# Attention of one decoder layer: softmax and scores ahead of the last memory tile, heads and samples in pairs

**Trace summary.** One profiled execution on the slowest core, in us unless ns is written; L12 is line 12 of the kernel. 1 busy time (PEld: TensorE's weight loads), 2 busy tenths in 40 slices (PEclk: granted clock), 3 DMA queues, 4 the chain that ended last, 5 costly groups with the idle time before them and its releaser, 6 DMA issues.

```text
span 2557.8 us, 23579 instructions
## 1 busy us (share of the span) xinstructions
PE 2116.3 (83%) x7943; PEld 1305.6 (51%) x7943; DVE 1236.4 (48%) x2259; ACT 325.2 (13%) x806; POOL 949.7 (37%) x1050
## 2 busy tenths in 40 slices
PE   8999999879999997999927777777777777777776
PEld 6887778746587873788812222222222222232222
DVE  5103777567122001016796465564655646545445
ACT  1001111134200010002111101011011010101101
POOL 2003888360300000001375454454544544444443
PEclk9999999979999998999959999999999999999999
DMA  9443333342434459546999999999999999999997
GB/s 354 141 146 140 131 103 129 113 142 81 132 131 151 138 183 372 211 148 249 377 362 425 424 424 425 424 424 424 425 424 424 424 424 424 424 424 423 424 425 287
DMA packets 107293, 758.02 MB, mean 296 GB/s; under 512 B 12952, under 2 KB 12984, under 8 KB 17800
## 3 DMA queue, kind: packets, MB, share of 16 engines
q0 software_dynamic: 82720, 582.35, 55.3%
q1 hardware_dynamic: 24496, 174.71, 18.8%
HBM read 748.72 MB, written 12.48 MB: 298 GB/s over the span
## 4 chain that ended last, share of the span: by engine, by line
PE 45%; DMA 40%; DVE 6%; issue 4%; POOL 4%; ACT 1%; POOLq 0%; SPq 0%; DVEq 0%; ACTq 0%
PE bank L337 16%; DMA sb_ring<-in_peer_v,sb_z_t 15%; DMA sb_m_t<-in_peer_v,sb_z_t 11%; PE bank L2107 8%; DMA sb_mk_t<-in_peer_v,sb_z_t 5%; PE bank L326 5%; PE bank L688 4%; PE bank L681 4%; DMA sb_mk_t<-in_peer_u,sb_z_t 3%; DMA sb_ring<-in_peer_u,sb_z_t 2%; POOL sb_ring L1956 2%; DMA sb_ring<-in_w_z 1%; PE bank L1228 1%; DMA sb_ring<-in_mem_v 1%; POOL sb_m_t L1956 1%
## 5 line engine op out<-in xcount | busy, mean ns | idle before, releaser
L2107 PE MATMUL bank<-sb_ring,sb_con 128*128 128x512 f32 x976 | 459.1, 615 | 195.2 <-DMA sb_ring<-in_peer_v,sb_z_t 193.9
L2107 PEld LDWEIGHTS bank<-sb_ring,sb_con 128*128 128x128 f32 x976 | 179.5, 193 | 473.3 <-issue 260.7
L2071 DVE SCALAR_TENSOR_TENSOR sb_ring<-sb_ring,sb_y_t 128x2048 f32<-128x2048 f32 x108 | 246.9, 2291 | 181.7 <-DMA sb_ring<-in_peer_u,sb_z_t 179.6
L2107 PE MATMUL bank<-sb_mk_t,sb_con 128*128 128x512 f32 x488 | 227.2, 609 | 79.3 <-DMA sb_mk_t<-in_peer_v,sb_z_t 79.3
L2107 PE MATMUL bank<-sb_m_t,sb_con 128*128 128x512 f32 x488 | 225.4, 605 | 68.1 <-DMA sb_m_t<-in_peer_v,sb_z_t 68.1
L2093 ACT ACTIVATE sb_con<-sb_con,sb_h_t 128x128 f32<-128x128 f32 x240 | 95.1, 401 | 1061.8 <-PE bank L2107 988.8
L337 PE MATMUL bank<-sb_x_t,sb_ring 128*128 128x264 f32 x1024 | 228.2, 386 | 0.0
L1956 POOL DMA_INDIRECT sb_ring<-in_peer_v,sb_z_t x132 | 143.7, 1089 | 220.8 <-PE bank L2107 194.7
L337 PEld LDWEIGHTS bank<-sb_x_t,sb_ring 128*128 128x128 f32 x1024 | 194.8, 190 | 33.0
L2107 PEld LDWEIGHTS bank<-sb_mk_t,sb_con 128*128 128x128 f32 x488 | 88.4, 191 | 218.1 <-issue 107.2
L2071 DVE SCALAR_TENSOR_TENSOR sb_mk_t<-sb_mk_t,sb_y_t 128x2048 f32<-128x2048 f32 x54 | 123.8, 2293 | 142.8 <-DMA sb_mk_t<-in_peer_u,sb_z_t 142.8
(11 more groups left out here) (443 smaller groups left out, 2801.5 us busy)
## 6 DMA issues: line engine op xcount, KB each, us to landing
sb_ring<-in_w_z SPq DMA_DIRECT2D x28, 1024.0 KB, 4.9
sb_ring<-in_w_xk SPq DMA_DIRECT2D x16, 1024.0 KB, 4.9
sb_ring<-in_w_xv SPq DMA_DIRECT2D x16, 1024.0 KB, 5.2
sb_ring<-in_w_out SPq DMA_DIRECT2D x16, 1024.0 KB, 4.8
sb_ring<-in_w_xq SPq DMA_DIRECT2D x16, 1024.0 KB, 4.8
sb_ring<-in_mem_k SPq DMA_DIRECT2D x16, 1024.0 KB, 7.9
sb_ring<-in_mem_v SPq DMA_DIRECT2D x16, 1024.0 KB, 8.4
sb_ring<-in_w_xo SPq DMA_DIRECT2D x16, 1024.0 KB, 4.9
```

The source lines that it names most:

```text
L2071: dve.scalar_tensor_tensor(out=SLOT[k], in0=SLOT[k], scalar=1.0, in1=XN[blk], op0=ALU.mult, op1=ALU.mult, accum_out=ACTV[:, bass.ds(i * 4 ...
L2107: mm = pe.matmul(bank[b0 + q][:, :], lhsT=DIAG[j], rhs=SLOT[k][:, q * 512:(q + 1) * 512], start=start, stop=stop)
```

**Old kernel.**

- median of 3 runs: 2561.85 us (2560.38 to 2562.19)
- profiled execution, own time: 2559.55 us
- its span in the profile: 2557.8 us
- TensorE matmul busy: 2116.3 us (83%)
- VectorE busy: 1236.4 us (48%)
- ScalarE busy: 325.2 us (13%)
- last memory tile, start to end: 492.5 to 501.4 us
- units 0 to 31 and the samples' scores: about 501 to 633 us
- granted TensorE clock, 510 to 530 us, in slices of 10 us: 0.50, 0.50
- granted TensorE clock, 580 to 640 us: 1.00

**Task.**

```python
def compress(k, w):                      # 32 keys to one, every 16
    ...
    blocks = jnp.concatenate([ch[:, :-1], ch[:, 1:]], axis=2)
    return jnp.einsum('bnjhd,hj->bnhd', blocks, w)

def nsa_attend(q, qpos, gates, ck, cv, kb, vb, kw, vw, kwpos):
    ...
    s_c = jnp.einsum('bthgd,bnhd->bhgtn', qg, ck).astype(F32) * scale \
        - slope[:, :, None, None] * dist_c.astype(F32)
    p_c = masked_softmax(s_c, dist_c >= 0)
    o_c = jnp.einsum('bhgtn,bnhd->bthgd', p_c.astype(cv.dtype), cv)
    ...                                  # the same for selected and window keys; the gated sum

def layer_sample(...):
    kc_all = jnp.concatenate([gather_pages(pool_kc, page_table), kc], axis=1)
    ...                                  # vc, ks, vs alike; window keys from buffers
    o_a = nsa_attend(q, qpos, gates, ck, cv, kb, vb, kw_all, vw_all, kwpos)
```

**Modification.** Seven edits, all in the attention. (1) The three first steps of the compressed softmax are done for both blocks of queries, then the rest; ScalarE takes both exponentials, and the exponential of unit 0, before it copies the last memory tile. (2) The first scores come ahead of that tile on TensorE. (3) The buffers of scores become four, three of them in `s5s`, so that they don't overlap the memory input; those of turned weights become four. (4) The pages of the first two samples are fetched ahead of the memory stores. (5) The two heads of a pair are scored in alternation, on rows 0 to 63 and 64 to 127 of the array. (6) Their values are multiplied in alternation, on columns 0 to 63 and 64 to 127. (7) Samples go in the order 0, 2, 4, 6, 1, 3, 5, 7, and are scored two at a time, in alternation on two groups of 32 columns.

```diff
 def pool_front(pool):
-            pool.wait_ge(S("evac"), tiles_before["glu"])
-            pool.dma_start(A["m_k"]...), pool.dma_start(A["m_v"]...)
 def pe_by_token(pe):
+            pe.wait_ge(S("evac"), tiles_before["glu"] - 2)
+            pe_scores(pe, 0)
             pe_mem_tile(pe, ST - 1)
-            pe.wait_ge(S("evac"), tiles_before["glu"] - 2)
 def act_by_token(act):
             act_mem_tile(act, ST - 2)
-            act_mem_tile(act, ST - 1)
             for qb in range(QB):
-                act.wait_ge(S("c_d"), 9 * qb + 3)
+                act.wait_ge(S("c_d"), 3 * qb + 3)
                 act.activation(CW[qb], CW[qb], ACT.Exp, scale=SCALE).then_inc(S("c_e"), 1)
 def dve_compressed(dve):
                 do(dve.tensor_tensor(w, w, cm..., ALU.subtract))
+            for qb in range(QB):
+                ...
                 dve.wait_ge(S("c_e"), qb + 1)
 def pe_compressed(pe):
+            pe.wait_ge(S("evac"), tiles_before["glu"])
...
-        SC = [m_t[:, b * 512:(b + 1) * 512] for b in range(3)]
-        PT = [m_t[:, 1536 + b * 512:1536 + (b + 1) * 512] for b in range(3)]
+        DEEP_U = 4
+        SC = [s5s[:, 0:512], s5s[:, 512:1024], s5s[:, 1536:2048], m_t[:, 0:512]]
+        PT = [m_t[:, 512 + b * 512:1024 + b * 512] for b in range(DEEP_U)]
...
+        def pe_scores(pe, pair):
+            qb, hp, g, _, nk, _ = unit(2 * pair)
+            if pair:
+                pe.wait_ge(S("att_m"), 3 * (2 * pair - 1) + 1)
+            for a, keys in ((0, K_SEL + hp), (256, K_WIN + hp)):
+                for hh in range(2):
+                    r = slice(64 * hh, 64 * hh + 64)
+                    mm = pe.matmul(bank[hh][:, a:a + nk], lhsT=Z[r, 4 * hp + g, qb * P:(qb + 1) * P], rhs=Z[r, keys, 0:nk],
+                                   start=True, stop=True, tile_position=(64 * hh, 0))
+                    if a:
+                        mm.then_inc(S("att_s"), 1)
...
+        def pe_values(pe, pair):
+            pe.wait_ge(S("att_pt"), 2 * pair + 2)
...
             for r in range(2):
                 for k in range(n):
+                    for hh in range(2):
+                        mm = pe.matmul(out[hh], lhsT=VN[...], rhs=PT[(2 * pair + hh) % DEEP_U][...],
+                                       start=False, stop=last, tile_position=(0, 64 * hh))
...
+        SAMPLES = (0, 2, 4, 6, 1, 3, 5, 7)
+        def pe_sample_scores(pe, pair):
+            slots = [arrived(pe, "dk", 2 * pair + k) for k in range(2)]
+            pe.wait_ge(S("cmp_s"), COMPRESSED_V * (2 * pair + 2))
             for hp in range(2):
+                for a in range(3):
+                    for k in range(2):
+                        b, at = SAMPLES[2 * pair + k], slots[k] * D
+                        rows = slice(32 * (b // 2), 32 * (b // 2) + 32)
+                        ...
+                        mm = pe.matmul(out, lhsT=qs(hp, b), rhs=keys, start=first and a < 2, stop=last,
+                                       tile_position=(0, rows.start), skip_group_check=True)
+            mm.then_inc(S("dk_used"), 2)
 def pe_middle(pe):
-            pe_scores(pe, 0)
-            pe_scores(pe, 1)
             pe_compressed(pe)
-            for u in range(UNITS + 2):
-                ...
+            for pair in range(UNITS // 2 + 1):
+                if pair + 1 < UNITS // 2:
+                    pe_scores(pe, pair + 1)
+                if pair:
+                    pe_values(pe, pair - 1)
+                if pair < UNITS // 2:
+                    pe_turn(pe, 2 * pair)
+                    pe_turn(pe, 2 * pair + 1)
+                    if pair % 4 == 3:
+                        pe_sample_scores(pe, pair // 4)
 def act_middle(act):
                 act_exp(act, u)
                 if u == 0:
+                    act_mem_tile(act, ST - 1)
                     act_compressed(act)
 def pool_middle(pool):
+            pool.wait_ge(S("idx"), 3)
+            pool_key_pages(pool, 0, 2)
             pool_new_rows(pool)
-            pool_caches(pool)
+            pool_memory(pool)
+            pool_key_pages(pool, 2, TS)
+            pool_value_pages(pool)
```

More of the change, by code:

```diff
@@ L810, in pool_front @@
             pool.dma_start(A["s5_s"], s5s[:, 4 * ST * TS:6 * ST * TS]).then_inc(S("stored"), 16)
-            pool.wait_ge(S("evac"), tiles_before["glu"])
-            pool.dma_start(A["m_k"].rearrange("t p n -> p t n"), MK).then_inc(S("m_stored"), 16)
-            pool.dma_start(A["m_v"].rearrange("b p n -> p b n"), MV).then_inc(S("m_stored"), 16)
         VN = c_st[:, 0:1024].rearrange("p (b n) -> p b n", b=QB)
@@ L974, in dve_compressed @@
                 do(dve.tensor_tensor(w, w, cm.unsqueeze(2).to_broadcast([P, HEADS, 16]), ALU.subtract))
+            for qb in range(QB):
+                cm, cr = (small[:, 96 + 32 * qb + 16 * k:112 + 32 * qb + 16 * k] for k in range(2))
+                w = CW[qb].rearrange("p (k n) -> p k n", n=16)
                 dve.wait_ge(S("c_e"), qb + 1)
@@ L990, in pe_compressed @@
         def pe_compressed(pe):
+            pe.wait_ge(S("evac"), tiles_before["glu"])
             for qb in range(QB):
-                pe.wait_ge(S("c_d"), 9 * (qb + 1))
+                pe.wait_ge(S("c_d"), 12 + 6 * qb)
                 for hp in range(2):
@@ L1030, in dve_unit @@
                 qb, hp, g, hh, nk, head = unit(u)
-                b, bk = u % 3, u % 2
+                b, bk = u % DEEP_U, u % 2
                 sc = SC[b][:, 0:2 * nk].rearrange("p (r n) -> p r n", r=2)
                 dve.wait_ge(S("att_s"), u + 1)
-                if u >= 3:
-                    dve.wait_ge(S("att_t"), u - 2)
+                if u >= DEEP_U:
+                    dve.wait_ge(S("att_t"), u - DEEP_U + 1)
                 m(dve.scalar_tensor_tensor(
@@ L1040, in dve_unit @@
                 oqb, _, _, _, onk, ohead = unit(u - 1)
-                ob = (u - 1) % 3
+                ob = (u - 1) % DEEP_U
                 dve.wait_ge(S("att_e"), 2 * u)
@@ L1061, in act_exp @@
         def act_exp(act, u):
-            nk, b = unit(u)[4], u % 3
+            nk, b = unit(u)[4], u % DEEP_U
             act.wait_ge(S("att_m"), 3 * (u + 1))
@@ L1079, in act_keep @@
         def act_keep(act, u):
-            nk, b = unit(u)[4], u % 3
+            nk, b = unit(u)[4], u % DEEP_U
             act.wait_ge(S("att_t"), u + 1)
-            if u >= 3:
-                act.wait_ge(S("att_pv"), u - 2)
+            if u >= DEEP_U:
+                act.wait_ge(S("att_pv"), u - DEEP_U + 1)
             act.activation(PT[b][:, 0:2 * nk], bank[3 + u % 2][:, 0:2 * nk], ACT.Copy).then_inc(S("att_pt"), 1)
[L1086 to L1091, removed]
+        def pe_values(pe, pair):
+            qb, hp, g, _, nk, _ = unit(2 * pair)
+            pe.wait_ge(S("att_pt"), 2 * pair + 2)
+            if pair == 0:
                 pe.wait_ge(S("cvz"), 2)
@@ L1095, in pe_values @@
                 pe.wait_ge(S("att_o"), pair - 1)
-            out = bank[5 + pair % 2][64 * hh:64 * hh + 64, 0:P]
+            out = [bank[5 + pair % 2][64 * hh:64 * hh + 64, 0:P] for hh in range(2)]
             n = nk // P
-            pe.matmul(out, lhsT=CVZ[:, hp, g, hh, :], rhs=CPT[qb][:, hp * P:(hp + 1) * P], start=True, stop=False,
-                      tile_position=(0, 64 * hh))
+            for hh in range(2):
+                pe.matmul(out[hh], lhsT=CVZ[:, hp, g, hh, :], rhs=CPT[qb][:, hp * P:(hp + 1) * P], start=True, stop=False,
+                          tile_position=(0, 64 * hh))
             for r in range(2):
                 for k in range(n):
[L1102 to L1105, removed]
+                    last = r == 1 and k == n - 1
+                    for hh in range(2):
+                        a = r * 256 + (2 * hp + hh) * HD
+                        mm = pe.matmul(out[hh], lhsT=VN[:, k, a:a + HD],
+                                       rhs=PT[(2 * pair + hh) % DEEP_U][:, (r * n + k) * P:(r * n + k + 1) * P],
+                                       start=False, stop=last, tile_position=(0, 64 * hh))
+                        if last:
+                            mm.then_inc(S("att_pv"), 1)
         def act_attended(act, pair):
@@ L1151, in dve_index, with pool_memory, pool_key_pages @@
             do(dve.tensor_copy(idx_i[:, :], small[:, 64:80]))
[L1153 to L1157, removed]
+        def pool_memory(pool):
+            pool.wait_ge(S("evac"), tiles_before["glu"])
+            pool.dma_start(A["m_k"].rearrange("t p n -> p t n"), MK).then_inc(S("m_stored"), 16)
+            pool.dma_start(A["m_v"].rearrange("b p n -> p b n"), MV).then_inc(S("m_stored"), 16)
+        SAMPLES = (0, 2, 4, 6, 1, 3, 5, 7)
+        def pool_key_pages(pool, lo, hi):
+            for n in range(lo, hi):
+                b = SAMPLES[n]
+                free(pool, start["dk"] + n)
+                s, by, _ = full["dk", n]
                 at_ = lambda o, n=256: ring[:, s * D + o:s * D + o + n]
@@ L1163, in pool_caches, with pool_value_pages @@
```

(34 more changed lines are left out.)

**Effect.** Faster: a run takes 0.77% less time than it did.

| | before | changed |
|---|---|---|
| median | 2561.11 us (2559.84 to 2562.19, 4 runs) | 2541.03 us (2539.82 to 2544.77, 4 runs) |
| ratio | | 0.9923, 95% interval 0.9908 to 0.9939 (15.6 to 23.6 us less) |
| profiled execution, own time / span | 2559.55 / 2557.8 us | 2541.34 / 2539.1 us |
| last memory tile | 492.5 to 501.4 us | 493.7 to 503.2 us |
| first turn (unit 0) | 512.6 us | 504.9 us |

The kernel became 20.1 us faster. "Ring" is the stretch of the 32 units and the samples' scores; "first turn" is TensorE's first transposes of unit 0, where the ring is taken to begin.

What follows compares the result with a forecast made beforehand. No engine was full: handoffs among TensorE, VectorE and ScalarE set the attention's pace, with VectorE the bound after the change. Savings of 8.5 + 7 + 8, about 23 us, gave 2539 us, range 2525 to 2552.

Steps and rivals of the forecast that it cites:

- First turn 8.5 us earlier: Start of the attention: softmax and first scores run under the last memory tile, so unit 0's transposes start at about 504.
- The wait of 6.85 us for pages goes: First sample: its pages go out some 20 us sooner, ahead of the memory stores, so VectorE waits 7 us less.
- The ring, 8 us: Units and samples' scores: side by side, nearly half of TensorE's 27.4 and 19.6 us goes; 8 of VectorE's 26 us gained.
- VectorE becomes the bound: In the attention's handoffs: VectorE's own work is untouched, so it limits the pace once its waits for scores shrink.
- a bubble of 2 us at each of four places: Two samples scored in one piece and both score banks refilled at once: VectorE waits some 2 us at four places.
- Everything behind the ring moves up with it: After the attention's units and samples' scores: all savings lie on the chain of waits, so what follows starts earlier too.
- The feared other side: TensorE gets half its clock through the ring's 132 us, bubbles double and eat the start's 15 us: 2570 us; slower 0.04.

**Why the prediction was right.**

The forecast was 2539 us, 23 us less, from three savings: 8.5 us at the head of the ring (the stretch of the 32 units and the samples' scores, which begins with the first turn, TensorE's transposes of unit 0), 7 us of waiting for the first sample's pages, and 8 us in the ring itself. Measured were 2541.0 us, 20.1 us less.

**The main cause.** Most of the gain comes from the head of the ring, and only from its two edits together. With softmax and first scores ahead of the last memory tile and the first pages ahead of the memory stores, but heads and samples one at a time as before, the kernel took 14.4 us less (11.5 to 20.0). The pages alone gave 4.2 us less, the earlier softmax and scores alone 2.3 us more: VectorE then waited 16.43 us for pages that landed at 524.2 us, issued behind the memory stores. Two things must be ready before the first sample can be compressed, the units ahead of it and its pages; whichever is earlier only waits for the other.

**The pairs** added the remaining 5.7 us (20.1 - 14.4; the intervals overlap, but the end of the ring shows it too, 610.8 against 620.1 us). That is the balance of two larger amounts. With pairs kept as groups, but their matmuls in turn, the kernel was 5.8 us slower than with heads and samples one at a time; running them side by side was worth 11.5 us, and most of that is the samples: with only the samples in turn 10.1 us were lost. At a granted clock of 1.00 a block of two samples took 2.80 us on TensorE side by side and 5.04 us in turn, and all four blocks lie on the chain of waits at full length. The Trainium skill, page "TensorEngine Tiling (Array Packing)", section "Key Properties", says that different tiles of the array can load weights and multiply in parallel; the trace agrees, by 2.8 against 5.0 us. The fourth buffer of scores and of turned weights and the new order of the samples came with the pairs and were not tried alone.

**The terms, one by one.**

- First turn 8.5 us earlier: 7.7 us. The tile itself started 1.2 us later, behind the scores, and ran 0.7 us longer, at a granted clock of 0.66 in place of 0.83 (490 to 500 us).
- The wait of 6.85 us for pages goes: it is gone, and with the pages alone the ring from first turn to end took 113.5 in place of 120.6 us, 7.1 us less.
- The ring, 8 us: from first turn to end 105.9 in place of 120.6 us, 14.8 us less, of which 7.1 are the pages; 7.7 are left. Against the kernel with only the head changed, whose ring took 114.8 us, it is 8.9 us. The size was right, the way was not. The forecast said that VectorE becomes the bound. It did not: it was busy for 76.6 of the 95 us from 505 to 600 us, where it had been busy for 65.5. It still waits. The forecast also counted a bubble of 2 us at each of four places, behind the blocks of samples. That came: VectorE waited 2.16, 2.04 and 1.09 us for scores behind the first three blocks; no scores follow the fourth.

```profile
528.56 0.42 DVE L1040 SCALAR_TENSOR_TENSOR sb_s5s<-sb_con,bank 128x256 f32<-128x256 f32 x1 [2.16 <-PE bank L1023]
...
553.18 0.69 DVE L1040 SCALAR_TENSOR_TENSOR sb_s5s<-sb_con,bank 128x512 f32<-128x512 f32 x1 [2.04 <-PE bank L1023]
```

  Not counted was a second bubble. Both banks of scores are refilled at once, and the refill waits until VectorE has taken the second head's scores. After every fourth unit the compression of a sample stands ahead of that, and TensorE idles: seven times, 19.1 us in all. Timeline of TensorE in the changed kernel, three of the seven:

```profile
558.90 1.17 PE L1023 MATMUL bank<-sb_z_t 64*128 64x256 f32 x8 [2.76 <-DVE sb_m_t L1040]
...
572.40 2.08 PE L1023 MATMUL bank<-sb_z_t 64*128 64x256 f32 x8 [2.75 <-DVE sb_m_t L1040]
...
587.52 2.08 PE L1023 MATMUL bank<-sb_z_t 64*128 64x256 f32 x8 [2.76 <-DVE sb_m_t L1040]
```

  What TensorE does afterwards is late, and the exponential behind it on ScalarE as well. The chain of waits behind the first of these three (start, duration, what):

```profile
558.16 0.69 DVE sb_m_t L1040
558.90 1.17 PE bank L1023 x8
560.07 0.62 PE bank L1101 x4
560.69 1.71 PE bank L1108 x16
562.40 1.04 PE bank L1080 x4
563.50 0.46 issue
563.96 1.09 ACT sb_s5s L1069 x4
565.07 0.17 DVE sb_small L1047
```

  Compression and the second head's scores on VectorE, then scores, values and turns on TensorE, then the exponential, for which VectorE waits until 565.07 us. At the seven places these waits are 1.35, 1.37, 1.36, 0.78, 1.80, 1.76 and 1.09 us, 9.5 of the 11.0 us of waits for exponentials; before, there were 1.9 us. So the waits for scores fell by more than the forecast counted (from 26.2 to 11.9 us), those for exponentials, which it did not count, rose by 9.1 us, and that the balance came near 8 us is luck.
- Everything behind the ring moves up with it: this term was mis-sized. The ring ended 22.5 us earlier, the execution 18.7 us. From the values of the samples to the scores of the cross-attention the changed kernel took 278.3 us (647.4 to 925.7), the kernel before 273.2 (669.8 to 943.0). Part of that stretch, in windows, first the changed kernel, then before (busy us of TensorE, its weight loads, VectorE, ScalarE and GpSimd, granted clock, DMA share, GB/s):

```profile
677.50:697.50 20.00, 16.14 (x50) 12.70 (x51) 14.12 (x22) 2.72 (x5) 0.00 (x0) 0.74 0.00 0
```

```profile
700.00:720.00 20.00, 16.91 (x76) 14.16 (x75) 13.20 (x20) 1.66 (x4) 0.00 (x0) 1.00 0.16 52
```

  At the same place behind the ring the granted clock was 0.74 in place of 1.00, and 50 matmuls were done in place of 76. Whether the change does that stays open. Six other kernels were traced, each once: the stretch took 273.0 to 274.2 us in four of them, 278.3 us in the one with only the head changed and 277.2 us in the one with only the samples in turn. Two of the four short ones have the changed head and the groups as well (pairs in turn, one sample at a time), so no single edit goes with the longer stretch.
- The feared other side, half the clock through the whole ring, came in part: the mean granted clock from 505 to 600 us was 0.78, and 0.82 before. The scores of a pair show both levels: behind an idle of 2.75 us, at 572.40 us, they took 2.08 us at a granted clock of 0.50 (1.2 GHz), behind a block of samples, at 580.63 us, 1.13 us at 1.00 (2.4 GHz). Not each idle did it: at 558.90 us, behind 2.76 us, they took 1.17 us at 0.91.

```profile
572.40:574.48 2.08, 2.08 (x10) 1.25 (x12) 1.50 (x6) 1.09 (x4) 0.00 (x0) 0.50 0.00 0
580.63:581.76 1.13, 1.13 (x16) 0.75 (x12) 0.08 (x1) 0.57 (x3) 0.00 (x0) 1.00 0.32 36
```

**What to carry to other kernels.**

Where two inputs meet, read from the trace when each is ready: moving one of them up is worth nothing, or less, while the other comes later, and both together may give several times the sum. Overlap on the array pays for matmuls that stand on the chain of waits at full length, as the samples' blocks did: look for those first. Grouping work so that it can overlap has a price of its own: here the kernel with groups whose matmuls ran largely in turn was 5.8 us slower than the one without groups. The traces show how a group loses time: it waits for its last input and frees its buffers together. That this makes up the whole 5.8 us was not tried apart.

**What the runs showed of the hardware.**

All durations here were read where the granted clock was 1.00 (2.4 GHz), from the starts that the profile gives.

- Two samples side by side, on two groups of 32 columns, took as long as one alone: 2.80 us (577.83 to 580.63 us in the changed kernel; one sample 614.42 to 617.22 us in the kernel before). In turn they took 5.04 us.
- Matmuls on two column groups do not need to alternate in the program to overlap, but overlap more when they do. With the first head's values ahead of the second's in the program, the second's began at 521.75 us, while the first still had matmuls to start at 521.96 and 522.17 us (granted clock 0.50, 1.2 GHz). A pair's values took 1.08 us so (529.96 to 531.04 us), and 0.80 us in alternation (553.08 to 553.88 us); one head alone took 0.80 us (548.47 to 549.27 us in the kernel before).
- The scores of a pair of heads, on two row groups, took from their start to the next matmul 0.64 us in alternation (504.25 to 504.89 us) and 0.65 us in turn (529.31 to 529.96 us). For one head alone they took 0.63 us (549.64 to 550.27 us in the kernel before): it was enough that the four stood together.
